# Row tables of a mixture-of-experts step as exact bf16 parts, and twelve groups instead of six that form their rows from the tokens on chip

**Trace summary.** One profiled execution on the slowest core, in us unless ns is written; L12 is line 12 of the kernel. 1 busy time (PEld: TensorE's weight loads), 2 busy tenths in 40 slices (PEclk: granted clock), 3 DMA queues, 4 the chain that ended last, 5 costly groups with the idle time before them and its releaser, 6 DMA issues.

```text
span 962.3 us, 13485 instructions
## 1 busy us (share of the span) xinstructions
PE 916.7 (95%) x5093; PEld 490.3 (51%) x5093; DVE 435.9 (45%) x794; ACT 187.9 (20%) x309; POOL 96.0 (10%) x204
## 2 busy tenths in 40 slices
PE   5899999999999999999999999989999989999995
PEld 2455567676555588544444444534545444454432
DVE  5129966644782346564333333233233323333267
ACT  3150601213001003112222222111121212211121
POOL 3000000000000000202221221111111201111100
PEclk9999999999999999999999999999999999999998
DMA  9998463624587374899999999999999999999995
GB/s 345 355 405 316 137 220 140 203 89 134 200 313 273 117 298 167 320 362 364 423 419 420 422 420 417 422 420 420 420 420 420 421 422 420 420 420 421 421 419 225
DMA packets 85035, 322.06 MB, mean 335 GB/s; under 512 B 10084, under 2 KB 38936, under 8 KB 56040
## 3 DMA queue, kind: packets, MB, share of 16 engines
q1 hardware_dynamic: 70368, 289.43, 75.8%
q0 software_dynamic: 9216, 22.22, 5.9%
q10 hardware_dynamic: 5384, 9.51, 2.7%
HBM read 298.36 MB, written 34.11 MB: 345 GB/s over the span
## 4 chain that ended last, share of the span: by engine, by line
PE 84%; DMA 8%; DVE 4%; issue 2%; ACT 1%; SPq 1%; DVEq 0%; POOLq 0%
PE bank L624 25%; PE bank L1923 19%; PE bank L653 13%; PE bank L2116 4%; PE bank L2102 4%; DMA arena<-in_w_mod_dram 4%; PE bank L610 3%; DMA arena<-expert_rows 3%; PE bank L2015 2%; PE bank L2144 2%; PE bank L604 2%; PE bank L577 2%; PE bank L642 1%; ACT arena L635 1%; DVE arena L638 1%
## 5 line engine op out<-in xcount | busy, mean ns | idle before, releaser
L624 PE MATMUL bank<-arena 128*32 128x512 f32 (+2 forms) x1568 | 258.2, 600 | 7.6 <-issue 7.6
L1923 PE MATMUL bank<-arena 128*128 128x384 f32 x640 | 210.4, 488 | 2.4 <-ACT arena L1710 2.4
L624 PEld LDWEIGHTS bank<-arena 128*32 128x32 f32 (+2 forms) x1568 | 89.8, 124 | 171.5 <-issue 171.4
L1923 PEld LDWEIGHTS bank<-arena 128*128 128x128 f32 x640 | 120.4, 190 | 86.2 <-issue 5.4
L653 PE MATMUL bank<-arena 128*32 128x512 f32 (+2 forms) x784 | 131.4, 596 | 4.7 <-issue 4.0
L653 PEld LDWEIGHTS bank<-arena 128*32 128x32 f32 (+2 forms) x784 | 43.2, 122 | 69.6 <-issue 68.9
L658 DVE SCALAR_TENSOR_TENSOR arena<-bank,arena 128x512 f32<-128x512 f32 x36 | 27.0, 751 | 106.3 <-PE bank L653 106.1
L463 DVE SCALAR_TENSOR_TENSOR arena<-arena 128x2048 f32<-128x2048 f32 x28 | 64.6, 2349 | 19.0 <-DMA arena<-in_w_mod_dram 18.1
L666 ACT ACTIVATE arena<-arena 128x1024 f32<-128x1024 f32 x36 | 41.3, 1148 | 162.9 <-DVE arena L662 159.2
L638 DVE TENSOR_TENSOR arena<-arena,bank 128x256 f32<-128x256 f32 x36 | 21.9, 608 | 85.4 <-ACT arena L635 85.4
L570 DVE TENSOR_TENSOR arena<-arena 128x288 f32<-128x288 f32 (+3 forms) x64 | 22.0, 381 | 82.1 <-POOL arena L567 41.1
(11 more groups left out here) (263 smaller groups left out, 810.5 us busy)
## 6 DMA issues: line engine op xcount, KB each, us to landing
arena<-in_w_up_e_dram SPq DMA_DIRECT2D x64, 1024.0 KB, 29.5
arena<-in_w_down_e_dram SPq DMA_DIRECT2D x64, 1024.0 KB, 29.1
arena<-in_w_gate_e_dram SPq DMA_DIRECT2D x64, 1024.0 KB, 27.5
arena<-in_w_mod_dram SPq DMA_DIRECT2D x24, 1024.0 KB, 7.8
arena<-in_w_in_dram SPq DMA_DIRECT2D x22, 1024.0 KB, 7.7
expert_rows<-arena SPq DMA_DIRECT2D x6, 2048.0 KB, 22.1
arena<-expert_rows SPq DMA_DIRECT2D x12, 1024.0 KB, 24.7
arena<-in_w_out_dram SPq DMA_DIRECT2D x4, 1024.0 KB, 5.9
```

Of the source, the lines that this page charges most:

```text
L624: ins = pe.matmul(bank[off:off + width, :], x_T[:, k, off:off + width], w[:, :, k, :], start=(k == 0), stop=(k == KT - 1))
L1923: ins = pe.matmul(ps[:, 0:TOK], w[:, k, P * (n % 2):P * (n % 2) + P], hT[:, k, :], start=(k == 0), stop=(k == KT - 1))
```

**Starting point.**

| from the page of the kernel before | |
|---|---|
| profiled execution, its span | 962.3 us (median time of the runs 964.67 us) |
| TensorE (PE) busy | 916.7 us, 95% |
| VectorE (DVE), ScalarE (ACT) busy | 435.9 us, 187.9 us |
| HBM traffic over the span | 345 GB/s; 417 to 424 GB/s in the slices 20 to 39 of 40 |
| L597, scatters / L591, gathers (POOL DMA_INDIRECT) | x34 / x30 |
| L635, SiLU (ACT), mean of one | 618 ns |
| L638, its product (DVE), mean of one | 608 ns |
| chain that ended last | PE 84%, DMA 8%, DVE 4%, issue 2% |

**Computes.**

```python
def moe(h, w_router, b_router, w_gate_e, w_up_e, w_down_e, w_gate_s, w_up_s, w_down_s):
    t = h.reshape(bsz * l, d)                       # 384 x 1024
    scores = jax.nn.sigmoid((t @ w_router).astype(jnp.float32))
    _, idx = lax.top_k(scores + b_router.astype(jnp.float32), TOP_K)      # 8 of 64 experts
    sel = jnp.take_along_axis(scores, idx, axis=-1)
    wts = sel / jnp.sum(sel, axis=-1, keepdims=True) * ROUTED_SCALE
    combine = jnp.sum(jax.nn.one_hot(idx, N_EXPERTS, dtype=jnp.float32) * wts[..., None], axis=1)
    hg = jnp.einsum('td,edf->tef', t, w_gate_e)     # 64 experts, 1024 x 256
    hu = jnp.einsum('td,edf->tef', t, w_up_e)
    act = jax.nn.silu(hg) * hu * combine[..., None].astype(t.dtype)
    routed = jnp.einsum('tef,efd->td', act, w_down_e)
    shared = (jax.nn.silu(t @ w_gate_s) * (t @ w_up_s)) @ w_down_s
    return (routed + shared).reshape(bsz, l, d)
```

**Patch.**

`table` is a product of bf16 operands with eight columns: token number and output row are each split into two parts that bf16 holds exactly, the weight into three; a first matmul with a row of ones puts in the value that marks an empty row. VectorE adds the parts up. The one-hot matrices are bf16; groups in `ON_CHIP` get a second, f32 one for the tokens. `ON_CHIP` has twelve entries.

```diff
-ON_CHIP = [15, 19, 23, 27, 31, 34]
+ON_CHIP = [7, 11, 13, 15, 17, 19, 23, 25, 27, 29, 31, 34]
...
         def pick(pool, b, s, e):
-            return pool.tensor_copy(qv[:, b % 2, s], vals[:, :, bass.ds(e, 1), :].rearrange("p t e v -> p t (e v)"))
+            pool.tensor_copy(qv[:, b % 2, s, :, 3:7], traits[:, :, bass.ds(e, 1), :].rearrange("p t e v -> p t (e v)"))
+            return pool.tensor_copy(qplace[:, b % 2, s, :], place_of[:, :, bass.ds(e, 1)].rearrange("p t e -> p (t e)"))
...
         def table(pe, b, s, off, width):
             for o, w in [(32, 32), (64, 64)] if (off, width) == (32, 96) else [(off, width)]:
+                pe.matmul(banks[7][o:o + w, 0:8], ones_half[:, o:o + w], far, start=True, stop=False)
                 for t in range(NT):
-                    ins = pe.matmul(banks[7][o:o + w, 0:4], onehot[b][:, t, o:o + w], qv[:, b % 2, s, t, :],
-                                    start=(t == 0), stop=(t == NT - 1))
+                    ins = pe.matmul(banks[7][o:o + w, 0:8], onehot[b][:, t, o:o + w], qv[:, b % 2, s, t, :],
+                                    start=False, stop=(t == NT - 1))
             return ins
...
-        def row_numbers(dve, b):
-            dve.tensor_tensor(rows_i[:, b, :], banks[7][:, 1:3], far, ALU.add)
-            dve.tensor_scalar(of_seq[:, 0, b:b + 1], banks[7][:, 1:2], CTX - FAR, None, ALU.is_lt)
-            dve.tensor_scalar(of_seq[:, 1, b:b + 1], banks[7][:, 1:2], CTX - FAR, None, ALU.is_ge)
-            return dve.tensor_copy(wt[:, b:b + 1], banks[7][:, 3:4])
+        def row_numbers(dve, x, b, times):
+            dve.tensor_reduce(row_sums, banks[7][:, 0:4].rearrange("p (j v) -> p v j", v=2), AX.X, ALU.add)\
+                .then_inc(x["summed"], 1)
+            dve.tensor_scalar(of_seq[:, 0, b:b + 1], banks[7][:, 0:1], float(CTX), None, ALU.is_lt)
+            dve.tensor_scalar(of_seq[:, 1, b:b + 1], banks[7][:, 0:1], float(CTX), None, ALU.is_ge)
+            dve.tensor_reduce(wt[:, b:b + 1], banks[7][:, 4:7], AX.X, ALU.add)
+            dve.wait_ge(x["summed"], times)
+            return dve.tensor_copy(rows_i[:, b, :], row_sums)
...
-        def rows_from_tokens(pe, b, part):
+        def rows_from_tokens(pe, part):
             for k in part:
                 for t in range(NT):
                     ins = pe.matmul(banks[k // 4][:, P * (k % 4):P * (k % 4) + P], h2[:, t, P * k:P * k + P],
-                                    onehot[b][:, t, :], start=(t == 0), stop=(t == NT - 1))
+                                    gather_hot[:, t, :], start=(t == 0), stop=(t == NT - 1))
...
                 for s, (rank, off, width) in enumerate(QUADS[i]):
-                    ins = mark(dve, i % 2, s, off, width)
+                    ins = mark(dve, onehot[i % 2], i, s, off, width)
+                    if i in ON_CHIP:
+                        ins = mark(dve, gather_hot, i, s, off, width)
...
-                link(dve.tensor_scalar(vals[:, t, :, 3], scores[:, t, :], weight_sum[:, one], ROUTED_SCALE,
+                dve.tensor_scalar(traits[:, t, :, 0], rank[:, t, :], low, None, ALU.add)
+                link(dve.tensor_scalar(scores[:, t, :], scores[:, t, :], weight_sum[:, one], ROUTED_SCALE,
                                        ALU.mult, ALU.mult))
+                for part in (1, 2):
+                    link(dve.tensor_copy(traits[:, t, :, part], scores[:, t, :]))
+                    link(dve.tensor_tensor(scores[:, t, :], scores[:, t, :], traits[:, t, :, part], ALU.subtract))
+                link(dve.tensor_copy(traits[:, t, :, 3], scores[:, t, :]))
```

More of the change, by code:

```diff
@@ L56 @@
 NXS = 6
-FAR = 8192.0
+FAR = 4096.0
 FIXED = 3
@@ L316, in program, with row_table @@
         mod_rows = at(a_rows, 3, 512)
-        vals = at(a_rows, NT, NE, 4)
-        onehot = [at(a, NT, ROWS) for a in (a_rows + 768, a_rows + 768 + NT * ROWS)]
-        places = [at(a, TOK) for a in (a_rows + 768, a_rows + 768 + NT * ROWS)]
+        place_of = at(a_rows, NT, NE)
+        traits = at(a_rows + NT * NE, 2 * NT * NE).bitcast(BF16).rearrange("p (t e v) -> p t e v", t=NT, v=4)
+        a_hot = a_rows + 3 * NT * NE
+        gather_hot = at(a_hot, NT, ROWS)
+        def row_table(a):
+            return at(a, NT * ROWS // 2).bitcast(BF16).rearrange("p (t r) -> p t r", t=NT)
+        onehot = [row_table(a) for a in (a_hot + NT * ROWS, a_hot + 3 * NT * ROWS // 2)]
+        places = [at(a, TOK) for a in (a_hot, a_hot + NT * ROWS)]
+        qplace = at(a_hot + 2 * NT * ROWS, 2, 2, NT)
+        assert a_hot + 2 * NT * ROWS + 4 * NT <= a_rows + 1536
         a_z = take(512)
@@ L343, in program @@
         actT_e = at(a_z + 1280, DE)
-        qv = at(a_z + 1536, 2, 2, NT, 4)
+        qv = at(a_z + 1536, 16 * NT).bitcast(BF16).rearrange("p (b s t v) -> p b s t v", b=2, s=2, t=NT)
         order_i = at(a_z + 1584, NE).bitcast(I32)
@@ L357, in program @@
         part_f = at(take(1), 1)
-        far = at(take(2), 2)
+        far = at(take(4), 4).bitcast(BF16)
+        row_sums = at(take(2), 2)
+        low = at(take(1), 1)
+        low_i = at(take(1), 1).bitcast(I32)
         most_f = at(take(1), 1)
         most_i = at(take(1), 1).bitcast(I32)
-        tok_far = at(take(2 * NT), 2, NT)
+        static = at(take(2 * NT), 2, NT)
         of_seq = at(take(8), 2, 4)
@@ L369, in program @@
         ones = at(take(P), P)
+        ones_half = ones.bitcast(BF16).rearrange("p (n h) -> p h n", h=2)[:, 1, :]
         stat = at(take(16), 16)
         stat2 = at(take(16), 16)
-        sem_names = ("mods_stored mods_spread sum_chain no_rows_ready rows_zeroed token_no_ready places_ready first_tile_summed spilled tile_folded cond_in strips_ready shared_in chosen_ready perm_ready order_ready vals_ready tokens_ready moe_done norm_w_in routed_ready final_sq final_sqrt final_ready mean_ready low_summed ssil_ready state_done out_done zeroed scale_ready norm2_in small_in x_in state_in wd_in lr_in mod_b_in router_in x_again_in "
+        sem_names = ("mods_stored mods_spread sum_chain rows_zeroed token_no_ready places_ready first_tile_summed spilled tile_folded cond_in shared_in chosen_ready perm_ready order_ready vals_ready tokens_ready moe_done norm_w_in routed_ready final_sq final_sqrt final_ready mean_ready low_summed ssil_ready state_done out_done zeroed scale_ready norm2_in small_in x_in state_in wd_in lr_in mod_b_in router_in x_again_in "
                      "act_chain dve_chain pool_chain mod_unit_used mod_unit_added mods_added "
@@ L476, in piece_arrived @@
             eng.wait_ge(done, 16 * among * times)
-        ex_names = ("picked onehot_done tab_done rows_ready rows_seen xtr_done xT_a xT_b gu_done sil_done act_done "
+        ex_names = ("summed picked onehot_done tab_done rows_ready rows_seen xtr_done xT_a xT_b gu_done sil_done act_done "
                     "actp_done actT_done y_done y_a y_b gate_begun gate_done").split()
@@ L501, in program @@
         y_e.append(at(a_end[1] + D, D))
-        onehot.append(at(a_end[2], NT, ROWS))
+        onehot.append(row_table(a_end[2]))
         pieces = [at(slot_parts[tail_slots[n // 3]][n % 3], 2, D) for n in range(4 * NT)]
@@ L566, in pick @@
         def pick(pool, b, s, e):
-            return pool.tensor_copy(qv[:, b % 2, s], vals[:, :, bass.ds(e, 1), :].rearrange("p t e v -> p t (e v)"))
-        def mark(dve, b, s, off, width):
-            return dve.tensor_tensor(onehot[b][:, :, off:off + width],
+            pool.tensor_copy(qv[:, b % 2, s, :, 3:7], traits[:, :, bass.ds(e, 1), :].rearrange("p t e v -> p t (e v)"))
+            return pool.tensor_copy(qplace[:, b % 2, s, :], place_of[:, :, bass.ds(e, 1)].rearrange("p t e -> p (t e)"))
@@ L571, in mark @@
+        def mark(dve, table, b, s, off, width):
+            return dve.tensor_tensor(table[:, :, off:off + width],
                                      deal[width].unsqueeze(1).to_broadcast([P, NT, width]),
-                                     qv[:, b % 2, s, :, 0:1].to_broadcast([P, NT, width]), ALU.is_equal)
+                                     qplace[:, b % 2, s, :].unsqueeze(2).to_broadcast([P, NT, width]), ALU.is_equal)
         def table(pe, b, s, off, width):
             for o, w in [(32, 32), (64, 64)] if (off, width) == (32, 96) else [(off, width)]:
+                pe.matmul(banks[7][o:o + w, 0:8], ones_half[:, o:o + w], far, start=True, stop=False)
@@ L739, in prepare @@
                         link(ins)
-                        place = qv[:, i % 2, s, :, 0:1]
+                        place = qplace[:, i % 2, s, :]
                         ins = pool.tensor_scalar(place, place, -1.0, float(width + 1), ALU.mult, ALU.add)
@@ L803, in transpose_x @@
                     pe.wait_ge(x["onehot_done"], i + 1)
-                    ins = rows_from_tokens(pe, i % 2, range(4 * part, 4 * part + 4))
+                    ins = rows_from_tokens(pe, range(4 * part, 4 * part + 4))
                 else:
@@ L892, in one_hot @@
                     dve.wait_ge(x["tab_done"], i - 1)
-                if i - 2 in ON_CHIP:
```

(59 more changed lines are left out.)

**Estimate beforehand.** The prediction weighed the DMA stream, 5 us less, against TensorE, no change: its 10 us delay was to be taken back by lost backlog at the end. The larger bound ruled: 965 us, range 958 to 975.

**Effect.** New time over old: 1.0043, so close to no change.

The changed kernel takes 967.93 us (median of five runs, 967.8 to 972.37) against 964.38 us for the kernel before in the same comparison: ratio 1.0043, 95% interval 1.0024 to 1.0063. It is 3.5 us slower.

What follows compares the result with a forecast made beforehand.

Steps and rivals of the forecast that it cites:

- VectorE's preparation, at the start: Before the first group: VectorE's longer preparation was forecast to add perhaps 1 us.
- six more groups on chip, with the faster table: Expert groups on TensorE: 17.05 us on chip against 13.0 gathered, so six more cost 24 us, less 2 by the table.
- faster table in the six old ones: Groups already on chip: the exposed table of 0.76 us was estimated to halve, giving back 2 us.
- faster table elsewhere: Groups with gathered rows: the table lies behind SiLU and its product, so a faster one brings perhaps 1 us.
- TensorE's waits, and the slow clock behind them: Over the experts: 7.6 us of TensorE waiting, most likely for weights, was to vanish, with a little clock lost there.
- what the end gives back: After the last scattered group: scatter and reading back lose backlogs of about 2 and 8 us, taking back TensorE's 10 us.
- Two bounds, the DMA stream and TensorE: Over the experts: DMA was forecast 5 us less, TensorE no change; the larger was to rule.
- The bound of the DMA stream: DMA engines over the experts: six gathers go, at 0.89 us per indirect transfer, so the stream gets 5.3 us shorter.
- A group costs 13.0 us with gathered rows and 17.05 us on chip: TensorE, gate to gate: group times before the change, from which six more on-chip groups were forecast to cost 24 us.

**Why the prediction held, and which of its terms were off.**

The forecast was 965 us and no change beyond 0.5%, with 958 to 975 us as the range; measured were 967.93 us, 0.43% more than the kernel before. The time is in the range, but the sign is clear of noise: the kernel is a little slower.

The main cause: six more groups formed from tokens give TensorE about 21.6 us more work, and the waits and the slack at the end that could take it up, 11.6 and 4.6 us, were smaller than that. Alone, with the old f32 tables, the twelve groups took 972.53 us against 964.42, 8.1 us more. The faster tables take part of that back, but only in the kernel with twelve groups: 972.53 to 967.93 us, while with six groups they gave nothing, 965.54 against 964.42 us.

Between the two profiled executions the sum is, in us (worked out from the distances between the groups' first gate products):

| term | forecast | traces |
|---|---|---|
| VectorE's preparation, at the start | +1 | +3.2, of it 1.4 by the preparation, 1.6 by a fall of the clock in this execution, 0.2 by work ahead of it |
| six more groups on chip, with the faster table | +24, less 2 | +21.6 |
| faster table in the six old ones | -2 | -2.9 |
| faster table elsewhere | -1 | -0.2, between the first two groups |
| TensorE's waits, and the slow clock behind them | -7.6 and a little | -11.6 |
| what the end gives back | -10 | -4.6 |
| sum | about 0 | +5.6 (5.5 by the rounded rows), and 3.5 by the medians |

That 965 us came within 3 us of the time is in part luck: the waits gave 2 to 3 us more than forecast and the end 5.4 us less, and these errors have opposite signs.

- *Two bounds, the DMA stream and TensorE, and the later one sets the end.* That was right, and so was which one: afterwards the chain ends on TensorE and the additions on VectorE behind it, with no DMA in it, and the DMA engines idle for 39% of 910 to 920 us. The bound of the DMA stream, foretold 5 us below the kernel before, was not what ended it: with all gathers put back, about 11 us of transfers more, the time rose by 4.2 us only, so the stream had some 7 us of slack, an estimate.
- *A group costs 13.0 us with gathered rows and 17.05 us on chip.* That carried over to the new groups, and the bf16 table, whose exposed 0.76 us the forecast had halved, brought more than the half: 0.19 us, and 16.47 us for the group.
- *A faster table brings next to nothing where it lies behind SiLU and its product.* Right: a group with gathered rows lasts 13.04 us with the old table and 13.05 us with the new one. With six groups on chip and the new tables, even the on-chip groups' gain was lost again in waits: TensorE waited 14.1 us ahead of gate and up, 7.6 before.
- *The end gives back all 10 us of TensorE's delay, since scatter and reading back lose their backlog.* This is the step that failed. The backlog did go: the last scatter landed after 3.4 us in place of 8.1, and the last reading landed at 951.6 us, 0.3 us later than before, though TensorE was 10 us later. But the reading back had been the last link only as long as it was late. Once it was early, TensorE's last group and the sums behind it were the chain, 43.9 us from the last group's first gate product to the end where it had been 48.5, so 4.6 us came back and not 10. The forecast compared the transfer's end with itself and never added up what TensorE still had to do behind the last group.
- *The preparation costs 1 us.* It was 1.4 us in the traces without a fall of the clock. Leaving out the split of the weights, 1.05 us of it, took the kernel from 967.93 to 967.02 us, and with six groups on chip from 965.54 to 964.40 us, each about 1 us and at the edge of the noise. The rest of the 3.2 us belongs to the profiled execution.

The Trainium skill, "Perfetto Trace Analysis", section Optimization Strategy, says that the most contended engine can change over time, and that a kernel may then gain from interleaving such regimes. The first half shows in the trace of the kernel before: its chain leaves TensorE at 900 us and lies on DMA for 38.2 of the 46.6 us from 902.23 to 948.83. No run here interleaves the regimes.

**What to carry to other kernels.**

Where two streams are both nearly full, work moved from one to the other costs nothing only as far as it fits into the waiting of the one that takes it and the slack at its end. Here these were 11.6 us (the slow clock behind the waits among it) and 4.6 us against 21.6 us of work; no run tried a number of groups between six and twelve. A transfer that ends the chain gives back, when it gets earlier, only the distance to the next chain, so follow what the engines still have to do behind it. A profile is one execution: before a term is sized by it, compare its time and clock with those of the other runs.

**What the runs showed of the hardware.**

Behind a wait of 1.8 us for the first one-hot matrix, the granted clock of TensorE fell to about half (0.54, the level of 1.2 GHz) in the profiled execution of the changed kernel, and four products took 3.38 us. Behind the same wait it stayed at 2.4 GHz in the run with the old six groups and the new tables and in the run with all gathers put back, and the four products took 1.91 us. So the same stretch of work comes with and without that loss of 1.5 us; what decides it is not shown. In the kernel before, waits of 3.50 and 2.58 us ahead of a gate product were followed by 8.51 and 8.78 us for what takes 7.1, and waits of 0.63 and 0.91 us by no loss. The Trainium skill, "TensorE: Matmul & The Clock Gate", section Part 1: The HAM clock gate, names these two states of the clock and says that the moment of the change varies from run to run; the traces agree as far as they go, with the fall in one of three executions.

The DMA engines moved 417 to 423 GB/s for some 480 us, most of it weights loaded from HBM. The Trainium skill, "DMA: Bandwidth & Descriptors", section Where 436 GB/s comes from, has the HBM side bind such transfers at about 358 GB/s, a figure that it works out as half of what one HBM stack gives two cores. This kernel runs on one core; here the measurement decides, and it is 420.

A table of six f32 products with four columns held TensorE for 0.76 us; one of four bf16 products with eight columns held it for 0.19 us, a quarter, though the number of products fell only by a third.
